# Hybrid decoder layer on eight cores: the receptance projection in PSUM bank 4, and three steps of an RWKV pass in other places

## The chip, the cores and the metric

The kernel runs on the 8 cores of one Trainium2 chip, the same program on every core. The time is device microseconds of the slowest core. A core has TensorE (PE: matmuls, and PEld for its weight loads), VectorE (DVE), ScalarE (ACT), GpSimd (POOL) and SyncE (SP, which issues most DMAs). Each engine works through its own instruction list in order and waits on semaphores for the others. Matmul results land in PSUM, which has 8 banks of 512 fp32 columns; DVE and ACT copy them out to SBUF.

## The reference, cut to what matters

One decoder layer over 1,024 prompt tokens and 8 sequences of 4 sample tokens: adaLN-modulated RMSNorm, one input projection, three mixers side by side (S5, RWKV-7, HGRN2), a gated merge, an output projection and a ConvFFN. The change lies in RWKV-7. For each of its 8 heads it computes

```
r, k, v, wd, ad, gd = split(p + (p_prev - p) * mu)        # p: projected input
decay = exp(-exp(-softplus(-(w0 + tanh(wd) @ w2)) - 0.5)); a = sigmoid(a0 + ad @ a2)
g  = sigmoid(gd) @ g2                                     # output gate
kk = k * k_k / norm(k * k_k);  k = k * (1 + (a - 1) * k_a)
s  = s * decay + (s @ -kk) (kk * a)^T + v k^T             # per token
y  = s @ r
y  = (groupnorm(y) * ln_w + ln_b + sum(r * k * r_k) * v) * g
```

The group norm needs the mean of y and then the mean of (y - mean)^2 over the 64 channels of a head.

## The kernel before

Activations lie channel by token: 128 partitions of channels, 1,032 columns of tokens (three column groups of 344). Every core computes the recurrences over all prompt tokens up to its own, and of its own 128 tokens the rest. The stages follow one another: adaLN and norm, input projections, S5 and HGRN2, then four **RWKV passes** (j = 0 to 3, two heads each), then the merge, the output projection and the FFN, whose weights stream in.

A pass handles 16 chunks of 64 tokens in matrix form. Its steps on PE, in program order, are: the products LA (`first_products`, banks 0 and 1, copied out by ACT) and KA (`products(j, 2, 2, ...)`, banks 2 and 3, masked by DVE); eight transposes `turned` in banks 4 and 7 (Bt, the second half of WX, Kt, Vt, copied out by ACT); a triangular inverse by doubling, whose levels l = 1 to 4 are each two products `yy` (copied out by ACT) and two products `zt` (merged by DVE's predicated copy, L2279, then transposed by DVE, L2250), and whose last level works on 32-wide blocks; U and X (`ux`, banks 0 to 3); the "window" products in banks 4 and 7; and a loop over the chunks (c = 1 to 15) that PE and DVE walk together, one carried state a step. At its end stand the group norm's two matmuls with `hones` (mean into bank 2, sum of squares into bank 3) and the output-gate matmul (bank 1).

Between these steps every engine does a piece of the **preparation of the next pass** (`beside`): PE projects key (k0, k1, k2), decay, rate, norm, receptance (r), value (v0, v1, v2) and bonus for pass j + 1; ACT copies them out and takes the functions; DVE mixes and multiplies them (`prep`: "k", "kk", "decay", "rate", "norm", "kp", "r", "a", "b", "bonus", "v"). "norm" puts the head sums of kk squared in banks 6, 7 and 5, which DVE copies out at L2096; "r" projects eight contraction tiles of 135 columns, four after level 3 and four after level 4, into bank 5; "a" makes A from KK, the reciprocal root (ACT's "root", L1641 and L1642) and WS; "b" makes B from it. In pass 3 there is no next pass, and PE computes the merge-gate tiles in those places instead (`gate_step`, banks 5 and 6 in turn). ACT takes them out in `save_gate` (L1580), and the first of those waits until DVE has made all of pass 3's operands, since the gates are stored over the preparation's tiles.

Banks are handed on by `take` and `give`: PE waits before it writes a bank until its last reader has counted. All order is the program's; no planner is in it. DVE ends a pass with C1 = y - mean, "bonus", the first level of the next inverse (`first_level`, which waits for ACT's copies of LA), PV = variance + eps (L2361), "v", and the normalised, gated y, after which `rw_done` counts. ACT takes the square of C1 (L1756), copies LA, and takes the root of PV (L1764, L1765); in the next pass it waits for `rw_done` before it writes WX, which shares its place with C1 and PV.

Every matmul of the kernel has the line of the helper `mm`, L658, or of `turn`, L662; plain DVE products have L1843 and L1846, ACT's plain copies L1442, and the DVE step that only raises a semaphore L2075.

Of the kernel before, what the change touches and what calls it, by code (L numbers as in the profile page):

```python
# [21 lines left out]
P = 128  # L22
# [85 lines left out]
def trunk(nc, I, O):  # L108
# [5 lines left out]
    with ctx:  # L114
# [311 lines left out]
        def prep_bank(j, b):  # L426

            return b if j else 6 if b == 7 else 7

        def both_banks(b):  # L430

# [208 lines left out]
        def _(pe):  # L640
# [3 lines left out]
            def take(*banks):  # L644

                for b in banks:
                    for name, n in last_read.get(b, ()):
                        pe.wait_ge(sem(name), n)
# [302 lines left out]
            def project(j, w, b, cols, reader, lo, hi):  # L951

                if lo == 0:
                    take(b)
                for k in range(lo, hi):
                    m = mm(pb[b][:, 0:cols.stop - cols.start], w[:, k, :], hT[:, k, cols], k == 0, k == KT - 1)
                if hi == KT:
                    m.then_inc(sem("proj_done"), 1)
                    give(reader, b)
# [7 lines left out]
            def prep(j, part, lo, hi):  # L967

                pair = slice(P * j, P * (j + 1))
                groups = range(lo, min(hi, G))  # L970
                r, key, val = (wslot(index[("rkv", j)], 1024 * q, 8, 128) for q in range(3))
                if part[0] == "k":
                    if part == "k0" and lo == 0:
                        arrived(index[("rkv", j)])
                    g = int(part[1])
                    project(j, key, prep_bank(j, (5, 6, 5)[g]), gcol(g), "k_ev", lo, hi)
                elif part == "decay":
                    pe.wait_ge(sem("lora_ready"), 2)
                    pe.wait_ge(sem("lora_in"), 32)
                    over_groups(j, Lwa[:, 0, pair], Lx, "lora_ev", groups)  # L980
                elif part == "rate":
                    over_groups(j, Lwa[:, 1, pair], Lx, "lora_ev", groups)
                elif part == "norm":
                    pe.wait_ge(sem("prep_fn"), 2 * j + 1)
                    over_groups(j, hones[:], Zn, "sums_ev", groups)
                elif part == "r":
                    project(j, r, prep_bank(j, 5), slice(O0 - 1, O0 + NO), "zr_ev", lo, hi)
                elif part == "bonus":
                    b = prep_bank(j, 6)
                    pe.wait_ge(sem("prep_made"), made(j, "bonus"))  # L990
                    take(b)
                    mm(pb[b][:, 0:WN], hones[:], Rc).then_inc(sem("sums_done"), 1)
                    give("sums_ev", b)
                else:
                    g = int(part[1])
                    project(j, val, prep_bank(j, (6, 5, 6)[g]), gcol(g), "v_ev", lo, hi)

            def beside(j, part, lo=0, hi=KT):

                if j < 3:  # L1000
                    prep(j + 1, part, lo, hi)
                else:
                    first, n, of = GATES_BESIDE[part]
                    for step_ in range(n * KT * lo // of, n * KT * min(hi, of) // of):
                        gate_step(first + step_ // KT, step_ % KT)
# [54 lines left out]
            def first_products(j):  # L1060

                pe.wait_ge(sem("prep_made"), made(j, "ab"))
                products(j, 1, 0, "la_done", "la_ev")
                if j in (1, 2):
                    beside(j, "k1", 0, 4)

            first_products(0)
            prep(0, "bonus", 0, KT)
            for j in range(4):
# [38 lines left out]

                pe.wait_ge(sem("prep_made"), made(j, "kp"))
                products(j, 2, 2, "ka_done", "ka_ev")  # L1110
                if j in (1, 2):
                    beside(j, "k1", 4, 8)
                else:
                    beside(j, "k0", 4 if j else 0, 8)
                    beside(j, "k1")
# [215 lines left out]
                take(3)  # L1331
                mm(pb[3][:, 0:WN], hones[:], SQ).then_inc(sem("post_done"), 1)
                give("post_ev", 3)
                take(1)
                mm(pb[1][:, 0:WN], Lw[:, P * j:P * (j + 1)], Lx[:, WIN]).then_inc(sem("post_done"), 1)
                give("post_ev", 1)
            for step_ in range(2 * (NC - KT - 1), KT * (3 * KT - after_pairs)):
                gate_step(after_pairs + step_ // KT, step_ % KT)

# [92 lines left out]
        def _(act):  # L1432
# [164 lines left out]
            def prep(j, part):  # L1597
                base = G + (2 * G + 1) * j
                if part[0] in "kv":

                    if j and part == "k0":
                        act.wait_ge(sem("prep_made"), 5 * j - 1)
                    if j and part == "v0":
                        act.wait_ge(sem("prep_made"), 5 * j)
                    g = int(part[1])
                    act.wait_ge(sem("proj_done"), base + g + 1 + (G + 1 if part[0] == "v" else 0))
                    for m in in_place(Zk if part[0] == "k" else Zv)(g, pb[prep_bank(j, ((5, 6, 5) if part[0] == "k" else (6, 5, 6))[g])], ACT.Copy):
                        pass
                    m.then_inc(sem(part[0] + "_ev"), 1)
                elif part == "decay":  # L1610
                    for g in range(G):
                        act.wait_ge(sem("sums_done"), 10 * j + g + 1)
                        nc.scalar.activation(WS[:, gcol(g)], pb[prep_bank(j, (6, 7, 5)[g])][:, 0:GW], ACT.Sigmoid,
                                             bias=par("rw_w0", j)).then_inc(sem("lora_ev"), 1)
                elif part == "rate":
                    for g in range(G):
                        act.wait_ge(sem("sums_done"), 10 * j + G + g + 1)
                        nc.scalar.activation(AS[:, gcol(g)], pb[prep_bank(j, (6, 7, 5)[g])][:, 0:GW], ACT.Sigmoid,
                                             bias=par("rw_a0", j)).then_inc(sem("lora_ev"), 1)
                elif part == "square":  # L1620
                    act.wait_ge(sem("prep_sums"), 3 * j + 1)
                    nc.scalar.activation(Zn, KK, ACT.Square).then_inc(sem("prep_fn"), 1)
                elif part == "exps":
                    PC = sets[j % 2][5]
                    if j:
                        nc.scalar.preload_act_table_set("natural_log_exp_and_others")
                    act.wait_ge(sem("prep_sums"), 3 * j + 2)
                    nc.scalar.activation(C2, CW[:, WIN], ACT.Exp, scale=-C_DECAY).then_inc(sem("decays"), 1)
                    nc.scalar.activation(PC[:, 0:NC], CW[:, RCH - 1:TP:RCH], ACT.Exp, scale=-C_DECAY).then_inc(sem("decays"), 1)
                    nc.scalar.activation(PC[:, NC:], CW[:, TP + LS - 1::LS], ACT.Exp, scale=-C_DECAY).then_inc(sem("decays"), 1)  # L1630
                    act.wait_ge(sem("decays"), 5 * j + 3)
                    nc.scalar.activation(CW, CW, ACT.Exp, scale=C_DECAY).then_inc(sem("decays"), 1)
                    nc.scalar.activation(WS, WS, ACT.Exp, scale=-C_DECAY).then_inc(sem("decays"), 1)
                elif part == "r":
                    act.wait_ge(sem("proj_done"), base + G + 1)
                    b = prep_bank(j, 5)
                    copy(Zr[:, O0 - WB:1 + WP], pb[b][:, 0:1 + NQ])
                    copy(Zr[:, 2 + WP:2 + WP + LS], pb[b][:, 1 + NQ:1 + NO]).then_inc(sem("zr_ev"), 1)
                elif part == "root":
                    act.wait_ge(sem("prep_sums"), 3 * (j + 1))  # L1640
                    step(nc.scalar.activation(Zn, Zn, ACT.Ln, scale=2.0 ** 30))  # L1641
                    nc.scalar.activation(Zn, Zn, ACT.Exp, scale=-0.5).then_inc(sem("prep_fn"), 1)  # L1642
# [186 lines left out]
        def _(dve):  # L1829
# [438 lines left out]
            for j in range(4):  # L2268
# [7 lines left out]
                for l in range(1, LAST):  # L2276
                    for s in range(2):
# [4 lines left out]
                dve.wait_ge(sem("zt_done"), level_at(j, LAST, 0))  # L2282
                step(v.copy_predicated(XT[:, :, 32:64], m_lt[:, LAST, 32:64].bitcast(words).unsqueeze(1).to_broadcast([P, UN, 32]),
                                       unit32(2)), "zt_ev")
                beside(j, "r")
                dve.wait_ge(sem("ux_done"), 2 * j + 2)
                step(v.tensor_copy(UX[:, 8:16, :], both_banks(2)), "ux_ev_d")

# [6 lines left out]
                                m_ar[q, 1, :].unsqueeze(1).unsqueeze(1).to_broadcast([64, 2, 2 - i, RCH]), MUL),  # L2295
                             "dve_step" if i or not hh else "window_ev")

                beside(j, "a", "b")

                def carry(c):  # L2300
                    step(v.tensor_scalar(Sb[:, c, :], pb[2 + c % 2][:, col64(c // 2)], PC[:, c:c + 1], None, MUL), "s_ready")  # L2301
# [53 lines left out]
                step(stt(C1, pb[2][:, 0:WN], -1.0 / 64, y, MUL, ADD), "post_ev")  # L2355
                told("gn_ready")
                beside(j, "bonus")
                if j < 3:
                    first_level(j + 1)
                dve.wait_ge(sem("post_done"), 3 * j + 2)  # L2360
                step(v.tensor_scalar(PV, pb[3][:, 0:WN], 1.0 / 64, GN_EPS, MUL, ADD), "post_ev")  # L2361
                told("gn_ready")
                beside(j, "v")
                dve.wait_ge(sem("gn_fn"), 2 * (j + 1))
                step(tt(C1, C1, PV, MUL))
# [151 lines left out]
```

## Time and profile before

| | |
|---|---|
| time, median of 3 runs | 903.78 us (899.24 to 906.78) |
| profiled execution, time | 897.85 us |
| its span on the slowest core (core 1) | 896.0 us; the 8 cores 880.1 to 896.0 |
| busy PE / PEld / DVE / ACT / POOL | 797.5 / 612.9 / 478.9 / 247.9 / 75.3 us |
| chain that ended last | PE 71%, DVE 15%, DMA 7%, ACT 3%, issue 2% |
| the four RWKV passes | about 335.5 to 707 us from the span's start |

A run's time is taken around the whole execution; the profiled one is 1.85 us longer than its span. Times in the rows below count from the span's start. A row of the timeline gives the start, the duration, the engine and line, the operation, what it writes and reads with the shape, how many instructions were merged into it, and in square brackets how long the engine stood idle before and what released it. A matmul in fp32 shows as two instructions.

### The profile page before, as it was taken

Reading aid. Unit: us, or ns where it says so; the run is one execution under the profiler, and the core shown is the slowest. Engines: PE = TensorE matmul, PEld = TensorE weight load, DVE = VectorE, ACT = ScalarE, POOL = GpSimd, SP = SyncE. Lnnn points to the kernel's source line nnn. Section 1 sums busy time; section 2 is a strip of 40 time slices with the busy share of each in tenths; the row PEclk is TensorE's granted clock in tenths of the full one; section 3 lists DMA queues with packets and bytes.
Section 4 is the critical chain, followed back from the end, with each engine's and each line's share of the span. In section 5 each row is a group of like instructions: output and inputs, shape, how many; then the busy total and the mean of one; then the engine's idle time right before and its main releaser. Section 6 shows DMA issues by size and latency. Waiting matters only on the chain.

```text
span 896.0 us, 21934 instructions; the slowest of 8 cores (880.1 to 896.0 us)
## 1 busy us (share of the span) xinstructions
PE 797.5 (89%) x9588; PEld 612.9 (68%) x9588; DVE 478.9 (53%) x1098; ACT 247.9 (28%) x530; POOL 75.3 (8%) x217
## 2 busy tenths in 40 slices
PE   4698799989899689799989988997999797999996
PEld 3255566665455457665777567756998796999995
DVE  0448999954167854664675458466134235333335
ACT  3331102040232325401541046203411201322223
POOL 7004970000000000000000000000000000000000
PEclk9789788888779879899999999898999998899998
DMA  8951104032452550002000200002624399899900
GB/s 258 309 171 38 57 0 107 1 101 72 153 188 101 188 148 1 2 3 71 7 2 3 95 7 2 2 23 82 226 105 143 96 285 298 264 286 295 301 19 29
DMA packets 69551, 101.67 MB, mean 113 GB/s; under 512 B 2896, under 2 KB 41424, under 8 KB 69456
## 3 DMA queue, kind: packets, MB, share of 16 engines
q1 hardware_dynamic: 67008, 96.88, 33.8%
q10 hardware_dynamic: 2448, 3.39, 1.3%
q8 instruction: 76, 1.25, 0.6%
q14 instruction: 19, 0.16, 0.1%
HBM read 98.99 MB, written 1.27 MB: 112 GB/s over the span
## 4 chain that ended last, share of the span: by engine, by line
PE 71%; DVE 15%; DMA 7%; ACT 3%; issue 2%; SPq 1%; DVEq 0%; ACTq 0%
PE ps L658 69%; DMA W<-in_w_ada 7%; DVE arena L1843 3%; PE ps L662 2%; DVE arena L2250 1%; DVE mixer L1843 1%; DVE arena L1846 1%; DVE arena L2279 1%; DVE xo L1846 1%; DMA W<-in_w_in 1%; DVE Y L1843 1%; DVE Y L1846 1%; ACT arena L1442 1%; DVE Y L2096 1%; DVE hT L1843 1%
## 5 line engine op out<-in xcount | busy, mean ns | idle before, releaser
L658 PE MATMUL ps<-hT,W 128*128 128x134 f32 (+2 forms) x1520 | 361.7, 389 | 16.3 <-DVE Y L2096 11.6
L658 PEld LDWEIGHTS ps<-hT,W 128*128 128x128 f32 x1520 | 239.4, 201 | 89.4 <-DVE Y L2096 12.0
L658 PEld LDWEIGHTS ps<-arena 64*64 64x64 f32 (+3 forms) x6088 | 181.2, 137 | 93.8 <-issue 57.4
L658 PE MATMUL ps<-arena 64*64 64x64 f32 (+6 forms) x6088 | 217.7, 231 | 26.2 <-DVE arena L2361 5.9
L1442 ACT ACTIVATE arena<-ps 128x512 f32<-128x512 f32 (+9 forms) x188 | 85.4, 480 | 259.3 <-PE ps L658 247.4
L658 PE MATMUL ps<-hT,arena 128*128 128x134 f32 x896 | 108.0, 283 | 4.6 <-DVE hT L2401 4.6
L658 PEld LDWEIGHTS ps<-hT,arena 128*128 128x128 f32 x896 | 106.7, 195 | 5.2 <-issue 4.2
L1846 DVE SCALAR_TENSOR_TENSOR arena<-arena,PAR 128x134 f32<-128x134 f32 x88 | 31.5, 358 | 77.0 <-ACT arena L1810 74.6
L1843 DVE TENSOR_TENSOR arena<-arena 128x200 f32<-128x200 f32 (+13 forms) x84 | 43.2, 514 | 41.1 <-PE ps L658 37.7
L633 POOL COPY arena<-arena 128x4 f32<-128x4 f32 x22 | 4.1, 187 | 597.1 <-DMA arena<-in_conv_state 597.1
L2279 DVE COPY_PREDICATED arena<-mixer,ps 128x512 f32<-128x512 uint32 x32 | 23.5, 733 | 45.2 <-PE ps L658 44.6
L658 PE MATMUL ps<-W,arena 128*32 128x512 f32 x192 | 33.6, 833 | 12.5 <-DMA W<-in_w_ada 12.5
L2301 DVE TENSOR_SCALAR arena<-ps,arena 128x64 f32<-128x64 f32 x64 | 18.1, 284 | 36.0 <-PE ps L658 35.0
L1843 DVE TENSOR_TENSOR hT<-arena 128x134 f32<-128x134 f32 (+1 forms) x38 | 18.8, 496 | 31.2 <-ACT arena L1487 29.6
L1526 ACT ACTIVATE arena<-ps 128x344 f32<-128x344 f32 x18 | 8.2, 457 | 79.0 <-PE ps L658 79.0
L2250 DVE STREAM_TRANSPOSE arena<-arena 128x512 f32<-128x512 f32 x40 | 28.5, 712 | 1.4
L662 PE MATMUL ps<-ident,arena 128*128 128x128 f32 x144 | 20.3, 288 | 9.2 <-DVE flag L1976 8.9
L662 PEld LDWEIGHTS ps<-ident,arena 128*128 128x128 f32 x144 | 18.0, 150 | 12.8 <-DVE flag L1976 9.1
L658 PE MATMUL ps<-arena,ones 128*128 128x344 f32 x48 | 16.1, 501 | 11.9 <-ACT arena L1479 11.9
L1533 ACT ACTIVATE arena<-ps 128x344 f32<-128x344 f32 (+1 forms) x12 | 5.5, 456 | 75.8 <-PE ps L658 75.8
L658 PEld LDWEIGHTS ps<-W,arena 128*32 128x32 f32 x192 | 6.0, 129 | 25.8 <-DMA W<-in_w_ada 14.0
L1843 DVE TENSOR_TENSOR arena<-arena,mixer 128x64 f32<-128x64 f32 (+3 forms) x42 | 19.7, 468 | 4.9 <-ACT arena L1442 3.6
(238 smaller groups left out, 666.3 us busy)
## 6 DMA issues: line engine op xcount, KB each, us to landing
W<-in_w_ada SPq DMA_DIRECT2D x12, 2048.0 KB, 10.2
W<-in_w_in SPq DMA_DIRECT2D x8, 2048.0 KB, 9.3
arena<-in_w_up SPq DMA_DIRECT2D x16, 1024.0 KB, 9.4
arena<-in_w_down SPq DMA_DIRECT2D x8, 1024.0 KB, 7.2
W<-in_w_in SPq DMA_DIRECT2D x13, 512.0 KB, 7.7
W<-in_w_up SPq DMA_DIRECT2D x6, 1024.0 KB, 9.6
arena<-in_w_out SPq DMA_DIRECT2D x2, 2048.0 KB, 12.9
W<-in_w_down SPq DMA_DIRECT2D x3, 1024.0 KB, 6.8
```

What stands on the lines that cost most here:

```text
L633: pool.tensor_copy(u[:, :, NQ:NQ + 2], cvs[:, :, p, :]).then_inc(sem("u_in"), 1)
L658: return nc.tensor.matmul(out, lhsT, rhs, start=start, stop=stop, skip_group_check=True)
L662: return nc.tensor.transpose(out, in_, ident[0:n, 0:n])
L1442: return nc.scalar.activation(out, in_, ACT.Copy)
L1526: yield nc.scalar.activation(dst[:, gcol(g)], bank[:, 0:GW], fn)
L1533: yield nc.scalar.activation(prompt[:, g * GW:g * GW + n], bank[:, 0:n], fn)
L1843: return v.tensor_tensor(out, a, b, op)
L1846: return v.scalar_tensor_tensor(out=out, in0=a, scalar=s, in1=b, op0=op0, op1=op1)
L2096: step(v.tensor_scalar(Zn[:, gcol(g)], pb[prep_bank(j, (6, 7, 5)[g])][:, 0:GW], 1e-24, None, MAX), "sums_ev")
L2250: step(v.transpose(in_row(X, s), in_row(XT, s)), "x_ev")
L2279: step(v.copy_predicated(XT[:, units(s), :], eight(m_lt[:, l, :].bitcast(words)), by_unit(2 + s)), "zt_ev")
L2301: step(v.tensor_scalar(Sb[:, c, :], pb[2 + c % 2][:, col64(c // 2)], PC[:, c:c + 1], None, MUL), "s_ready")
```

## The change

The receptance projection for passes 1 to 3 goes into bank 4 instead of bank 5, and ACT reads it there. On DVE the step "a" moves from behind the window products to ahead of the copy of UX. At the end of a pass PE runs the matmul of the sum of squares ahead of the first half of the next pass's k1 projection (which `first_products` held until now), and DVE computes PV ahead of `first_level`. The output-gate matmul of passes 0 to 2 moves behind the KA products of the next pass; that of pass 3 stays.

```diff
+        def r_bank(j):
+            return 4 if j else prep_bank(0, 5)
...
-                    project(j, r, prep_bank(j, 5), slice(O0 - 1, O0 + NO), "zr_ev", lo, hi)
+                    project(j, r, r_bank(j), slice(O0 - 1, O0 + NO), "zr_ev", lo, hi)
...
                 products(j, 1, 0, "la_done", "la_ev")
-                if j in (1, 2):
-                    beside(j, "k1", 0, 4)
+
+            def output_gate(j):
+                take(1)
+                mm(pb[1][:, 0:WN], Lw[:, P * j:P * (j + 1)], Lx[:, WIN]).then_inc(sem("post_done"), 1)
+                give("post_ev", 1)
...
                 products(j, 2, 2, "ka_done", "ka_ev")
+                if j:
+                    output_gate(j - 1)
...
                 mm(pb[3][:, 0:WN], hones[:], SQ).then_inc(sem("post_done"), 1)
                 give("post_ev", 3)
-                take(1)
-                mm(pb[1][:, 0:WN], Lw[:, P * j:P * (j + 1)], Lx[:, WIN]).then_inc(sem("post_done"), 1)
-                give("post_ev", 1)
+                if j < 2:
+                    beside(j + 1, "k1", 0, 4)
+                if j == 3:
+                    output_gate(j)
...
-                    b = prep_bank(j, 5)
+                    b = r_bank(j)
                     copy(Zr[:, O0 - WB:1 + WP], pb[b][:, 0:1 + NQ])
...
-                beside(j, "r")
+                beside(j, "r", "a")
                 dve.wait_ge(sem("ux_done"), 2 * j + 2)
                 step(v.tensor_copy(UX[:, 8:16, :], both_banks(2)), "ux_ev_d")
...
-                beside(j, "a", "b")
+                beside(j, "b")
...
                 beside(j, "bonus")
-                if j < 3:
-                    first_level(j + 1)
                 dve.wait_ge(sem("post_done"), 3 * j + 2)
                 step(v.tensor_scalar(PV, pb[3][:, 0:WN], 1.0 / 64, GN_EPS, MUL, ADD), "post_ev")
                 told("gn_ready")
+                if j < 3:
+                    first_level(j + 1)
                 beside(j, "v")
```

## Rows read from the trace of the kernel before

**Rows 1.** Waits of PE, 335 to 616 us: total us, times, longest.
```profile
PE ps L658 <- DVE Y L2096: 11.6, 3, 3.9
PE ps L658 <- DVE arena L2361: 3.4, 2, 1.7
PE ps L658 <- DVE arena L1843: 3.1, 3, 1.0
```

**Rows 2.** Timeline of pass 1, levels 2 to 4 of the inverse.
```profile
451.27 3.81 PEld L658 LDWEIGHTS ps<-arena 64*64 64x64 f32 x128 [0.48 <-issue]
...
463.00 1.05 ACT L1633 ACTIVATE Y<-Y 128x1032 f32<-128x1032 f32 x1
463.53 1.62 DVE L2096 TENSOR_SCALAR Y<-ps 128x344 f32<-128x344 f32 x3
465.20 1.19 PE L658 MATMUL ps<-hT,W 128*128 128x135 f32 x8 [3.87 <-DVE Y L2096]
...
466.77 0.17 DVE L1843 TENSOR_TENSOR arena<-arena,goes_on 128x7 f32<-128x7 f32 x1
...
471.00 0.74 DVE L2279 COPY_PREDICATED arena<-mixer,ps 128x512 f32<-128x512 uint32 x1 [4.06 <-PE ps L658]
```

**Rows 3.** Timeline of passes 0 and 2, the same predicated copy of level 4.
```profile
375.91 0.73 DVE L2279 COPY_PREDICATED arena<-mixer,ps 128x512 f32<-128x512 uint32 x1 [4.76 <-PE ps L658]
...
566.97 0.73 DVE L2279 COPY_PREDICATED arena<-mixer,ps 128x512 f32<-128x512 uint32 x1 [4.84 <-PE ps L658]
```

**Rows 4.** Windows: stretch, length, busy us of five engines, clock, DMA share, GB/s.
```profile
120.00:270.00 150.00, 141.02 (x1211) 88.51 (x1211) 95.54 (x167) 34.66 (x82) 9.83 (x12) 0.80 0.30 94
335.50:707.00 371.50, 337.31 (x5964) 264.54 (x5962) 202.71 (x447) 115.41 (x219) 0.00 (x0) 0.97 0.14 47
466.50:469.90 3.40, 3.40 (x69) 3.40 (x69) 0.37 (x3) 0.60 (x1) 0.00 (x0) 0.50 0.02 5
```

**Rows 5.** Timeline of pass 1, from ACT's root to the first chunk step.
```profile
471.51 1.06 ACT L1642 ACTIVATE Y<-Y 128x1032 f32<-128x1032 f32 x1
...
484.98 1.22 DVE L2287 COPY arena<-ps 128x1024 f32<-128x1024 f32 x1 [3.06 <-PE ps L658]
...
489.08 1.23 DVE L1846 SCALAR_TENSOR_TENSOR Y<-Y 128x1032 f32<-128x1032 f32 x1
...
490.35 1.43 DVE L1846 SCALAR_TENSOR_TENSOR arena<-Y 128x1024 f32<-128x1024 f32 x2
...
491.85 1.16 PE L658 MATMUL ps<-arena 64*64 64x64 f32 x64
...
496.35 0.33 PE L658 MATMUL ps<-arena 64*64 64x64 f32 x4 [1.04 <-DVE arena L1843]
```

**Rows 6.** Timeline, end of pass 0 and start of pass 1.
```profile
424.10 0.37 ACT L1756 ACTIVATE arena<-arena 128x200 f32<-128x200 f32 x1 [9.64 <-DVE flag L2075]
...
424.82 2.58 PE L658 MATMUL ps<-hT,W 128*128 128x344 f32 x8
...
426.25 0.73 DVE L2257 COPY_PREDICATED arena<-mixer,arena 128x512 f32<-128x512 uint32 x1 [1.78 <-ACT arena L1442]
...
429.78 1.16 PE L658 MATMUL ps<-arena 64*64 64x64 f32 x64 [1.70 <-DVE arena L2361]
...
436.24 1.09 ACT L1442 ACTIVATE arena<-ps 128x512 f32<-128x512 f32 x2 [1.22 <-DVE flag L2075]
...
437.36 1.04 PE L662 MATMUL ps<-ident,arena 128*128 128x128 f32 x8
```

**Rows 7.** Timeline, end of pass 2 and start of pass 3.
```profile
614.96 0.61 PE L658 MATMUL ps<-arena 128*128 128x200 f32 x2 [1.23 <-ACT arena L1442]
...
618.08 1.99 PE L658 MATMUL ps<-arena 64*64 64x64 f32 x64 [2.52 <-DVE arena L2361]
...
620.00 7.45 PE L658 MATMUL ps<-hT,W 128*128 128x134 f32 x48
...
622.79 0.28 ACT L1580 ACTIVATE Y<-ps 128x134 f32<-128x134 f32 x1 [2.58 <-DVE flag L2075]
```

## The prediction

> **What bounds the kernel now.** The chain that ended last is mostly PE, so the question is where PE stands still inside the four RWKV passes. The table of busy time by stretch says how much there is to win: over the passes PE works 337.31 of 371.50 us, so 34.2 us are idle, at a granted clock of 0.97 on average [rows 4]. The list of PE's waits then says on what. In passes 0 to 2 it stands 11.6 us on L2096, DVE's copy of the norm sums, in three waits of 3.9; 3.4 us on L2361, PV, in two; and 3.1 us on plain DVE products, in three [rows 1]. The timeline around each of the three shows which instruction waits, and what would bind next. The change touches all three: bank 4 the first, the order at the end of a pass the second, "a" the third. Behind the passes everything is released by PE's last gate tiles and `rw_done`, so what the passes gain moves the merge and the FFN with their weight loads forward as a block.
>
> **Bank 4: the wait on the norm copies.** PE has finished level 3 at 465.20 - 3.87 = 461.33 and could start r, but r's bank 5 still holds the third group of norm sums. DVE reads those only after its level 3 transposes, from 463.53 to 465.15, so r starts at 465.20 [rows 2]. Level 4's products stand behind r on PE. Bank 4's last reader is ACT's copy of Vt, a whole inverse earlier, so the wait goes. What is late next? r takes 1.19 us, to 462.5. A product of level 4 takes 3.81 / 4 = 0.95 us (the row holds four of them). The first `yy` ends at 463.5, the second, behind the transpose that ends at 463.53, at 464.5. ACT comes free at 463.00 + 1.05 = 464.05 and needs about 0.55 for each copy (half of the 1.09 for two in rows 6), so both are out by 465.2, and the `zt` end near 465.7 and 466.6. DVE, however, has "norm" and "kp" to do until 466.77 + 0.17 = 466.94, and only then takes its predicated copy of level 4. So DVE becomes the bound of this stretch, and the gain is exactly the time it idled before that copy: 4.06 us in pass 1 [rows 2], 4.76 and 4.84 in passes 0 and 2 [rows 3]. Sum: **13.66 us**. PE still waits for the level 4 transposes, a little longer than now. The wait that moved, the window products on ACT's copy of r in bank 4, costs nothing: ACT copies r right behind its root, which ended at 471.51 + 1.06 = 472.57, and the window products come after those that the UX copy at 484.98 waited for [rows 5]. Queued behind ACT's r copy is only the copy of the last level, whose products come later still.
>
> Why is the gain over 3.87? The granted clock. Behind the stall PE ran at 0.50, its level of 1.2 GHz, for 466.5 to 469.9 [rows 4]. Had PE to run its level 4 products at half speed all the same, r would end at 463.5, the second `yy` at 467.3 and the first `zt` at 469.2: about 1.8 us gained instead of 4.06, and 2.5 in the other two, 6.8 in all. I take the full clock, because the wait that remains is under half of the one that came ahead of that stretch. 6.8 stays as the lower end.
>
> **"a" ahead of the UX copy.** DVE idles 3.06 us before the copy [rows 5]. "a" costs 1.23 + 1.43 and some gaps, 2.7 us in all, and fits; the root it needs ended at 472.57, 9 us before. The UX copy, the mask of the window and PE's next products into banks 2 and 3, which are queued behind it, stay in time. Ahead of the chunk loop DVE then has only "b" to do, so the first carry and the sum that makes Gm come up to 2.7 us earlier. Gm needs the block of products that ends at 491.85 + 1.16 = 493.01 and about 1.22 us (a copy of as many columns, L2287): 494.2. PE wants it at 496.35 - 1.04 = 495.3. The whole wait of 1.04 goes, in three passes: **3.1 us**. If "a" ran late it would be 0.
>
> **End of passes 0 and 1.** The sum of squares goes ahead of four k1 steps. ACT's square is ready at 424.10 + 0.37 = 424.47, and PE starts k1 at 424.82, so the matmul does not wait there either [rows 6]. PV is then done near 425.8, before `first_level` may start at 426.25, which waits for ACT's copies of LA: PV in front of it costs nothing. k1 takes 2.58 us more, and KA no longer waits for PV: PE gains 1.70. The gate matmul, now behind KA, finds LA copied long ago. But part is given back soon. ACT's copies of WX wait for `rw_done` at 436.24, which comes only about 0.5 earlier, the time that PV took between `first_level` and "v". PE's next transposes need the bank of the first of those copies, free at 436.24 - 0.5 + 0.55 = 436.3, where PE would be at 437.36 - 1.70 = 435.7. So 1.07 us of each pass stays: **2.1 us** in two. Ends: 0 and 3.4.
>
> **End of pass 2.** Here PE waits 1.23 us for LA before the gate matmul and 2.52 for PV before KA [rows 7]; both go, and the gate tiles could start 3.9 us earlier. Yet after the second tile the third needs bank 5, which ACT empties at 622.79, after 2.58 us of waiting until DVE has finished "v". That comes about 0.5 earlier, as above, at 622.3, and the copy takes 0.28. Two tiles are then left, at the pace of the row 7.45 x 32 / 48 = 5.0 us, until 627.5; they ended at 627.45 before. So I take **0**: one idle time of nearly 5 us instead of two. Ends: 3.9 gained if the copy were not the bound, 1.7 lost if another 3.4 us of half clock follow.
>
> **Sum:** 13.66 + 3.1 + 2.1 + 0 = 18.9 us off the profiled execution's 897.85: 879.0. The median of the runs shown is 903.78, which is 5.9 above it; the same gain makes it **885**.
>
> **The rivals.**
> Half clock stays: 6.8 + 3.1 + 2.1 = 12.0, so 892. For it: the half clock came at this place, and the longer idle times in passes 0 and 2 [rows 3] say that it held longer there. Against it: the stall itself goes. Chance 0.10.
> The wait is only passed on: r starts early, but level 4 waits for something else until its present time. What would remain is "a" and the end of the passes, 3.1 + 2.1 = 5.2, so 898.6. ACT's copies of `yy` stand behind the decay functions and could do this if those came 4 us later; the row that ends at 464.05 speaks against it. Chance 0.07.
> The change doesn't do what it says: bank 4's last reader is after all late, or "a" waits for its root and holds the UX copy. Then 13.66 or 3.1 fall away, and the time is between 888 and 899; the rows of the root and of DVE's idle time leave 9 us of room. Chance 0.03.
> Slower, a lower clock in the whole stage: PE was granted 0.80 in 120 to 270 us, where it was 94% busy with 128-row matmuls, against 0.97 in the passes, 91% busy [rows 4]. A denser pass stage could be held there. It would cost 337.31 x (0.97 / 0.80 - 1) = 72 us if all of PE's time followed, and with 18.9 gained the time is 957; the change loses from a mean of 0.92 downwards, where 337.31 x (0.97 / 0.92 - 1) = 18.3 is about the gain. Against it: idle time falls by only a twentieth of the stage, and much of the work is 64 by 64. Chance 0.03. The Trainium skill, "TensorE: Matmul & The Clock Gate", section "Seeing it yourself", says that a current limiter takes a die to 13/16 of its clock once three of its cores run dense matmuls. By that rule all eight cores in denser passes would give the 957; the trace agrees with it in the early stage and not in the passes, where the same eight cores held 0.97.
>
> **How the numbers follow.** The forecast, 885, has 0.77. Its ends: without any of the end-of-pass gains and with 1.7 lost, 888.7; with 3.4 and 3.9, 879.7; the runs shown scatter by up to 4.5 around their median, and the half clock reaches 892. That makes 877 to 893, which leaves out the passed-on wait, the failed change, the slower case and a little scatter. A measurement of this kernel tells about 1%, 9 us, from no change. Faster by over 1%: the forecast and the half clock, and part of the failed change, 0.88. Within: the passed-on wait and the rest, 0.09. Slower: 0.03.
>
> **What would show it.** PE's wait on L2096 should be gone, DVE's idle time before the level 4 copy too, and a PE wait of 1 to 2 us on the transposes L2250 left; no half clock in passes 0 to 2. The wait of 1.04 on Gm should be gone, with "a" lying in DVE's idle time before L2287. KA of passes 1 and 2 should not wait, the third transposes should, by some 0.6, on ACT. In pass 3 one PE wait of nearly 5 us on ACT's first gate copy should stand where two stood. I am wrong if DVE still idles before the level 4 copy, or if the granted clock of the passes falls below 0.95.

## The result, and the profile after

The changed kernel takes 892.04 us in the median (888.72 to 892.61), beside 903.78 for the kernel before, the median that the forecast starts from. The ratio on record is 0.9889, with a 95% interval of 0.9852 to 0.9926: faster by about 10 us (the two medians alone differ by 11.7), where 18.9 were forecast. Executions in which some cores of one die ran clearly longer than the others are left out of every comparison; where too few were left, no ratio is given, and cores that ran so in a profile (0 and 1 in two of them) are left out of its means.

The page of the profile after says what the page before said: mostly PE. It is the page's span, its busy times and its chain of waits by engine:

```profile
span 889.9 us, 21934 instructions; the slowest of 8 cores (875.7 to 889.9 us)
...
PE 801.5 (90%) x9588; PEld 614.1 (69%) x9588; DVE 479.0 (54%) x1098; ACT 247.6 (28%) x530; POOL 75.4 (8%) x217
...
PE 73%; DVE 15%; DMA 6%; ACT 3%; issue 2%; SPq 0%; DVEq 0%; ACTq 0%
```

The lines of the kernel moved by a few: `mm` is L662 now, `turn` L666, the norm copy L2107, the predicated copy of a level L2290, its transpose L2261, PV L2370, the gates L1591. PE's waits in passes 0 to 2 on core 0, the slowest (total us, times, longest):

```profile
PE ps L662 <- DVE arena L2261: 5.1, 3, 1.7
PE ps L662 <- DVE arena L2312: 2.7, 6, 0.9
PE ps L662 <- DVE Y L1854: 2.3, 3, 0.9
PE ps L666 <- ACT arena L1453: 1.3, 2, 0.6
```

The three waits on the norm copy and the three on Gm [rows 1] are not there any more; the 1.7 on the transposes of level 4 is new. So far it went as forecast. What a pass then costs depends on the core. Here is pass 1 of the changed kernel on core 5 and on core 0. A pass is taken, here and below, from DVE's first block transpose of its inverse (L2261) to that of the next pass (the columns of rows 4: stretch, length, busy us of five engines, granted clock, DMA share, GB/s):

```profile
418.05:507.11 89.06, 85.10 (x1488) 61.64 (x1487) 57.92 (x126) 31.14 (x58) 0.00 (x0) 1.00 0.08 27
...
426.45:518.64 92.19, 88.23 (x1488) 63.44 (x1487) 57.89 (x127) 31.11 (x58) 0.00 (x0) 0.96 0.08 26
```

Both run the same 1488 matmul instructions and stand idle for the same 3.96 us (length less PE's busy time). Core 5 has the full clock throughout, core 0 a mean of 0.96, and PE is busy for 3.13 us longer. The timeline of core 0 in pass 0, levels 3 to last, shows where:

```profile
370.03 1.62 DVE L2107 TENSOR_SCALAR Y<-ps 128x344 f32<-128x344 f32 x3
...
373.26 0.17 DVE L1854 TENSOR_TENSOR arena<-arena,goes_on 128x7 f32<-128x7 f32 x1
373.47 0.73 DVE L2290 COPY_PREDICATED arena<-mixer,ps 128x512 f32<-128x512 uint32 x1
...
376.56 1.20 PE L662 MATMUL ps<-arena 32*32 32x32 f32 x64 [1.71 <-DVE arena L2261]
...
377.69 2.14 PE L662 MATMUL ps<-hT,W 128*128 128x344 f32 x4
...
379.76 1.92 PE L662 MATMUL ps<-arena 32*32 32x32 f32 x64
...
381.61 4.28 PE L662 MATMUL ps<-hT,W 128*128 128x344 f32 x8
```

DVE goes from "kp" into the copy of level 4 without a pause, where it idled 4 to 5 us [rows 2, 3]. PE waits 1.71 for the transposes, and then runs slowly. The same four groups on core 5, behind the same wait:

```profile
371.30 1.20 PE L662 MATMUL ps<-arena 32*32 32x32 f32 x64 [1.71 <-DVE arena L2261]
372.43 1.42 PE L662 MATMUL ps<-hT,W 128*128 128x344 f32 x4
373.78 1.20 PE L662 MATMUL ps<-arena 32*32 32x32 f32 x64
374.91 2.58 PE L662 MATMUL ps<-hT,W 128*128 128x344 f32 x8
```

On core 0 the last three take 0.72, 0.72 and 1.70 us longer, 3.14 together. In pass 1 the difference between the cores was 3.13, so all of it lies here. The windows of core 0 give the granted clock there, once in each pass (the last of the four rows is the start of pass 3):

```profile
378.20:385.00 6.80, 6.80 (x74) 4.38 (x73) 2.90 (x10) 0.19 (x1) 0.00 (x0) 0.50 0.02 4
470.40:477.20 6.80, 6.80 (x73) 4.30 (x72) 3.05 (x11) 0.08 (x1) 0.00 (x0) 0.50 0.01 2
562.60:569.40 6.80, 6.80 (x73) 4.31 (x72) 3.04 (x11) 0.06 (x1) 0.00 (x0) 0.50 0.00 0
613.80:620.60 6.80, 5.32 (x24) 5.32 (x25) 3.86 (x12) 0.74 (x3) 0.00 (x0) 0.50 0.33 87
```

So the half clock (granted 0.50, which is 1.2 GHz) is back, at the last level of the inverse instead of level 4: 44 us behind the start of pass 1, where it came 39.5 behind it before [rows 4]. The stretches last 6.8 us, and in passes 0 to 2 PE is busy for the whole of each.

For the sum, passes 0 to 2 last 283.5 us on core 1 before and 273.7 on core 0 after, the slowest core of each profile: 9.8 gained. On core 5, which has no half clock there, they last 263.8: 19.7 gained on core 1, and 18.9 on the mean of the cores before, 282.7. Of the spans' difference, 6.1 us, the rest is that pass 0 starts 2.5 later (331.8 and 334.3) and that what follows pass 2 takes 1.2 longer (280.7 and 281.9).

### The profile page after: what moved, and what is told of

Same layout as the page of the kernel before. It is cut to its first block, busy times and chain, and to the rows that moved or that the text cites. A ratio compares the mean times of both kernels' runs of the same rounds, so it can differ in the third digit from the quotient of the medians.

```text
span 889.9 us, 21934 instructions; the slowest of 8 cores (875.7 to 889.9 us)
## 1 busy us (share of the span) xinstructions
PE 801.5 (90%) x9588; PEld 614.1 (69%) x9588; DVE 479.0 (54%) x1098; ACT 247.6 (28%) x530; POOL 75.4 (8%) x217
## 4 chain that ended last, share of the span: by engine, by line
PE 73%; DVE 15%; DMA 6%; ACT 3%; issue 2%; SPq 0%; DVEq 0%; ACTq 0%
PE ps L662 72%; DMA W<-in_w_ada 4%; DVE arena L1854 3%; DVE arena L2261 1%; PE ps L666 1%; DVE mixer L1854 1%; DVE arena L1857 1%; DVE xo L1857 1%; DVE arena L2290 1%; DMA arena<-in_xT 1%; DMA W<-in_w_in 1%; DVE Y L1854 1%; ACT arena L1453 1%; DVE Y L2107 1%; DVE hT L1854 1%
## 5 line engine op out<-in xcount | busy, mean ns | idle before, releaser
L662 PE MATMUL ps<-hT,W 128*128 128x134 f32 (+2 forms) x1520 | 367.4, 393 | 8.6 <-ACT Y L1591 6.8
L662 PEld LDWEIGHTS ps<-hT,W 128*128 128x128 f32 x1520 | 242.6, 203 | 83.6 <-issue 10.8
L662 PEld LDWEIGHTS ps<-arena 64*64 64x64 f32 (+3 forms) x6088 | 179.3, 136 | 87.2 <-issue 49.0
L662 PE MATMUL ps<-arena 64*64 64x64 f32 (+6 forms) x6088 | 216.0, 230 | 18.9 <-DVE arena L2261 5.1
L662 PE MATMUL ps<-hT,arena 128*128 128x134 f32 x896 | 107.8, 282 | 4.6 <-DVE hT L2412 4.6
L662 PEld LDWEIGHTS ps<-hT,arena 128*128 128x128 f32 x896 | 106.5, 194 | 5.0 <-issue 4.0
L662 PE MATMUL ps<-W,arena 128*32 128x512 f32 x192 | 32.3, 806 | 15.8 <-DMA W<-in_w_ada 15.8
L2290 DVE COPY_PREDICATED arena<-mixer,ps 128x512 f32<-128x512 uint32 x32 | 23.5, 733 | 32.9 <-PE ps L662 32.2
L666 PE MATMUL ps<-ident,arena 128*128 128x128 f32 x144 | 20.7, 291 | 10.4 <-DVE flag L1987 8.8
L2261 DVE STREAM_TRANSPOSE arena<-arena 128x512 f32<-128x512 f32 x40 | 28.5, 711 | 1.4
L666 PEld LDWEIGHTS ps<-ident,arena 128*128 128x128 f32 x144 | 17.8, 150 | 14.7 <-DVE flag L1987 9.0
L662 PE MATMUL ps<-arena,ones 128*128 128x344 f32 x48 | 16.9, 521 | 10.8 <-ACT arena L1490 10.8
L662 PEld LDWEIGHTS ps<-W,arena 128*32 128x32 f32 x192 | 5.9, 131 | 29.2 <-DMA W<-in_w_ada 17.2
L662 PEld LDWEIGHTS ps<-arena,ones 128*128 128x128 f32 x48 | 10.6, 223 | 16.6 <-issue 12.9
```

Source lines behind the costliest of these rows:

```text
L662: return nc.tensor.matmul(out, lhsT, rhs, start=start, stop=stop, skip_group_check=True)
L666: return nc.tensor.transpose(out, in_, ident[0:n, 0:n])
L2261: step(v.transpose(in_row(X, s), in_row(XT, s)), "x_ev")
L2290: step(v.copy_predicated(XT[:, units(s), :], eight(m_lt[:, l, :].bitcast(words)), by_unit(2 + s)), "zt_ev")
```

## The experiments

There were ten runs. The table has all of them, with the two kernels, as means over the cores of one profile each; the passes in which a stretch of half clock begins are counted on all cores (3 passes x 8 cores), and the last column is the ratio to the kernel before, timed beside it.

| kernel | passes 0 to 2 with half clock, of 24 | passes 0 to 2, us | pass 3 to the end, us | ratio [95%] |
|---|---|---|---|---|
| before | 24 | 282.7 | 280.8 | 1 |
| the change | 12 | 269.1 | 282.9 | 0.9889 [0.9852, 0.9926] |
| the change, again (e10) | 16 | 271.8 | 282.2 | 0.9896 [0.9858, 0.9934] |
| bank 4 alone (e1) | 16 | 273.8 | 281.7 | none |
| "a" alone (e2) | 24 | 280.3 | 280.5 | 0.9967 [0.9930, 1.0004] |
| pass end alone (e3) | 24 | 283.0 | 281.2 | 0.9992 [0.9956, 1.0027] |
| the change, old pass end (e8) | 18 | 271.5 | 282.2 | 0.9886 [0.9837, 0.9936] |
| the change, kp later (e4) | 0 | 261.4 | 281.2 | 0.9770 [0.9738, 0.9803] |
| the change, wait filled (e6) | 1 | 265.1 | 282.4 | 0.9800 [0.9759, 0.9841] |
| the change, gate wait (e5) | 8 | 267.0 | 277.2 | 0.9816 [0.9770, 0.9862] |
| kp later and gate wait (e7) | 1 | 261.2 | 275.3 | 0.9713 [0.9668, 0.9759] |
| before, norm wait filled (e9) | 2 | 278.2 | 279.0 | 0.9929 [0.9898, 0.9960] |

**Bank 4 alone**, in the kernel before:

```diff
-                    project(j, r, prep_bank(j, 5), slice(O0 - 1, O0 + NO), "zr_ev", lo, hi)
+                    project(j, r, r_bank(j), slice(O0 - 1, O0 + NO), "zr_ev", lo, hi)
...
-                    b = prep_bank(j, 5)
+                    b = r_bank(j)
```

> Only the receptance projection in bank 4; the other parts of the change undone. Two theories of why the change gained about 10 us instead of 18.9. Clock theory: every wait shrank by the forecast size, but the wait that is left in each pass (1.7 us on the level 4 transposes) still brings a half clock, and it now falls on work that PE is bound by, about 3.2 us for a stretch of 6.8 us. It expects PE's wait on the norm copies gone, DVE's idle time before the level 4 copy gone, half-clock stretches in passes 0 to 2 of some cores behind the last level, and 4 to 11 us off the time of before. Early-stage theory: the passes gain in full and the slow 0.81 clock ahead of them, on all eight cores in the profiled run after against four before, took the rest; it expects passes 0 to 2 shorter by 13.7 us on every core, and 13.7 off the time wherever the early stage is alike.

The norm wait goes and 1.7 us on the transposes come, three times, so bank 4 by itself makes both. Half clock stays in 16 of 24 passes. Its time has no ratio; two executions count, of 895.18 and 899.06 us. Pass 1 of core 0, one that has none:

```profile
420.27:511.44 91.17, 85.12 (x1488) 61.93 (x1487) 57.89 (x127) 31.13 (x58) 0.00 (x0) 1.00 0.08 27
```

Before, that pass took 95.2 on core 1: 4.0 less.

**"a" alone**, in the kernel before:

```diff
-                beside(j, "r")
+                beside(j, "r", "a")
...
-                beside(j, "a", "b")
+                beside(j, "b")
```

> Only the step a ahead of the UX copy. Both theories expect the wait of 1.04 us on Gm gone in three passes and nothing else moved, 3.1 us off. If the time does not move, that term was mis-sized, and PE only meets the next wait of the chunk loop.

The Gm wait goes, the norm waits stay (11.6 us in three). The passes are 2.4 us shorter, and the ratio 0.9967 is 3 us, but its interval takes in no change.

**The pass end alone**: the change, with the edits of the two runs above taken back.

```diff
-            return 4 if j else prep_bank(0, 5)
+            return prep_bank(j, 5)
...
-                beside(j, "r", "a")
+                beside(j, "r")
...
-                beside(j, "b")
+                beside(j, "a", "b")
```

> Only the end of a pass: sum of squares ahead of k1, PV ahead of the first level, output gate behind KA. Clock theory: 2.1 us gained at the ends of passes 0 and 1, and 1 to 3 lost at the start of pass 3, where one wait of 4.5 us with a half clock behind it stands in place of two waits of 1.2 and 2.5; in all between 2 off and 1 more. Early-stage theory: 2.1 off and nothing lost in pass 3.

No gain can be seen in the time or in the passes. The interval of the ratio reaches 4 us of gain, so the run says only that the term is small.

**The change with the old pass end**: the kernel before, with bank 4 and "a" ahead, both edits as shown.

> Bank 4 and the early a, with the old end of a pass. Clock theory: passes 0 and 1 lose the 2.1 us of the new end at most, pass 3 gains back the 2 us that its single long wait cost, so the time is that of the whole change within 2 us, 890 to 894. If the forecast's sizes of the new end were right, it is 2.1 slower, 894, and from pass 3's start as long as with the whole change.

The ratio is that of the whole change, 0.9886. Only a pass without half clock separates the two; pass 1 of core 2 here is one:

```profile
424.66:514.59 89.93, 84.90 (x1488) 61.83 (x1487) 57.91 (x126) 31.14 (x58) 0.00 (x0) 1.00 0.09 27
```

Beside it stand 91.17 with bank 4 alone and 89.06 with the whole change on core 5: "a" is worth 1.24 us a pass and the pass end 0.87.

**kp later.** In the changed kernel DVE's "kp" goes behind the copies of level 4, into the time in which it waits for PE's last level:

```diff
-                after_level = {1: ("decay",), 2: ("rate",), 3: ("norm", "kp"), 4: ()}
+                after_level = {1: ("decay",), 2: ("rate",), 3: ("norm",), 4: ("kp",)}
```

> The whole change, and on DVE the step kp (two products of 1,024 columns, 1.66 us) behind the level 4 copies instead of ahead of them, where DVE idles 5.3 us before the last level's copy. Both theories: the level 4 copies start 1.1 us earlier, PE's wait on the transposes falls from 1.7 to about 0.5, three passes gain 1.2 each. Clock theory: with the wait the half clock goes too, in passes 0 to 2 of all cores, so another 3.2 us in each pass of the cores that had it, and 8 to 12 us less than the whole change, about 882. Early-stage theory: only the 3.6 us, about 888.

The timeline of its slowest core, 6, in pass 0:

```profile
370.90 0.74 DVE L2290 COPY_PREDICATED arena<-mixer,ps 128x512 f32<-128x512 uint32 x1 [0.57 <-PE ps L662]
...
373.93 1.43 DVE L1854 TENSOR_TENSOR arena<-Y,arena 128x1024 f32<-128x1024 f32 x2
374.00 1.20 PE L662 MATMUL ps<-arena 32*32 32x32 f32 x64 [0.59 <-DVE arena L2261]
375.13 1.43 PE L662 MATMUL ps<-hT,W 128*128 128x344 f32 x4
```

"kp" starts as the transposes end. PE's wait falls from 1.71 to 0.59, and with it the half clock goes, on all cores in all three passes. Together these are 7.7 us shorter than with the change. The wait itself is 1.1 us shorter in each pass, which is 3.4 in three at most; the other 4.3 are put down to the clock.

**The wait filled.** Two matmuls whose result nobody reads stand in the 1.71 us wait of the changed kernel. Nothing comes earlier by them.

```diff
+                    if j < 3 and l == LAST - 1:
+                        take(5)
+                        w_ = wslot(index[("rkv", j + 1)], 2048, 8, 128)
+                        for k_ in range(2):
+                            mm(pb[5][:, 0:GW], w_[:, k_, :], hT[:, k_, gcol(1)])
```

> The whole change, and two matmuls of 344 columns on PE where it waits for the level 4 transposes, into bank 5, read by nobody: they fill some 1.3 of the 1.7 us of the wait and shorten no wait of any engine's result. Clock theory: the half clock goes from passes 0 to 2 though nothing comes earlier, passes 0 to 2 take the 264 us of the core that had no half clock, 5 less than the mean of 269, and the time is 5 to 8 us less than with the whole change, about 885. Rival (the half clock comes from the thin products of the inverse themselves, not from the wait): stretches of half clock stay where they were, 892 or a little more. If the fill takes longer than the wait, it costs up to 0.5 us a pass.

The timeline of core 0 in pass 0, and the window of the products behind the wait:

```profile
373.39 2.92 PE L662 MATMUL ps<-hT,W 128*128 128x135 f32 x14
...
376.87 1.20 PE L662 MATMUL ps<-arena 32*32 32x32 f32 x64 [0.56 <-DVE arena L2266]
378.00 1.42 PE L662 MATMUL ps<-hT,W 128*128 128x344 f32 x4
379.36 1.20 PE L662 MATMUL ps<-arena 32*32 32x32 f32 x64
380.49 2.58 PE L662 MATMUL ps<-hT,W 128*128 128x344 f32 x8
```

```profile
376.84:383.00 6.16, 6.13 (x141) 4.33 (x141) 2.09 (x8) 0.60 (x1) 0.00 (x0) 1.00 0.01 4
```

Work that is thrown away makes the kernel faster: 0.9800 against 0.9889, and the passes last 265.1 against 269.1. This is the run that settles the cause. The wait for DVE ends where it did (42.3 us behind the first block transpose of pass 0, which starts at 334.3 and 334.6), so no result comes earlier, and only the clock differs behind it. A single stretch of 3.4 us is left in 24 passes, and that at the end of a pass.

**The norm wait filled in the kernel before**, with five such matmuls into bank 4 behind level 3:

```diff
+                    if j < 3 and l == 3:
+                        take(4)
+                        w_ = wslot(index[("rkv", j + 1)], 2048, 8, 128)
+                        for k_ in range(5):
+                            mm(pb[4][:, 0:GW], w_[:, k_, :], hT[:, k_, gcol(1)])
```

> The kernel before, and five matmuls of 344 columns on PE where it waits for the norm copies behind level 3, into bank 4, read by nobody: some 3.2 of the 3.9 us of the wait are filled, and no result comes earlier but by the clock. Clock theory: the half clock behind that wait goes from passes 0 to 2 on all cores, a pass is shorter by the 1.5 us that a stretch of 3.4 us costs and by up to 3 where it lasted 6.8, passes 0 to 2 together 276 to 279 us instead of 282.7, and the time 4 to 7 us less than before. Rival (the clock follows the stage's thin products, not the wait): nothing moves.

The windows of core 0 (pass 1), and its timeline in pass 0:

```profile
423.08:516.74 93.66, 88.01 (x1498) 63.60 (x1497) 57.91 (x126) 31.20 (x58) 0.00 (x0) 1.00 0.08 26
```

```profile
363.76 3.16 PE L658 MATMUL ps<-hT,W 128*128 128x344 f32 x10
...
367.71 1.19 PE L658 MATMUL ps<-hT,W 128*128 128x135 f32 x8 [0.79 <-DVE Y L2101]
```

r still starts when DVE has copied the sums, and still the kernel gains 0.7%. So of the 95.19 us of pass 1 before, 1.53 were clock, and 2.49 (93.66 - 91.17) the wait itself.

**The gate wait.** At the start of pass 3 the first gate copy waits for DVE's "ab" instead of the later "v", and the fourth, the first that "v" is in the way of, takes over that wait:

```diff
-                if n == 0:
+                if n in (0, 3):
-                    act.wait_ge(sem("prep_made"), 20)
+                    act.wait_ge(sem("prep_made"), 20 if n else 19)
```

> The whole change, and ACT's first gate copy waits only until DVE has made A and B of pass 3, not its values; the fourth waits for the values (the first three gate tiles lie over the key's tile alone, the fourth over one that the values' mixing uses). Clock theory: in pass 3 PE's wait of 4.5 us on that copy falls below 1 us, the half clock behind it becomes shorter or goes, passes 0 to 2 stay as with the whole change (269 us on the mean of the cores, 274 where the half clock falls in all three), and the rest behind pass 3's start falls from 283 to about 278; 4 to 5 us less than the whole change, about 887. Rival: pass 3 is not on the path that sets the end, and only its own start moves; 892.

The timeline of its slowest core, 0, behind KA of pass 3:

```profile
603.87 0.46 ACT L1591 ACTIVATE Y<-ps 128x134 f32<-128x134 f32 x2
604.20 3.92 PE L662 MATMUL ps<-hT,W 128*128 128x134 f32 x32 [0.81 <-ACT Y L1591]
```

The wait is 0.81, and the two tiles behind it take 3.92 us. With the change the same place reads:

```profile
614.94 0.46 ACT L1591 ACTIVATE Y<-ps 128x134 f32<-128x134 f32 x2 [3.97 <-DVE flag L2086]
...
615.28 6.51 PE L662 MATMUL ps<-hT,W 128*128 128x134 f32 x32 [4.51 <-ACT Y L1591]
```

3.7 us of wait and 2.6 of clock; from pass 3 to the end the mean falls from 282.9 to 277.2.

**Both**, kp later and the gate wait, each with its edit as shown:

> The whole change with kp behind the level 4 copies and the early gate copy. Clock theory: both gains add, passes 0 to 2 at 261 us, from pass 3's start 277 to 279 instead of 281, about 878. Rival: the gate copy adds nothing, 882.

The ratio is 0.9713, with a half clock in one pass of 24: this version beats both kernels. Its two gains add up (in the passes 261.2, as with kp alone; behind them 275.3).

**The change once more**, without an edit, beside the norm wait filled and the kernel before:

> The whole change once more, timed beside the kernel before on one chip. Clock theory: passes 0 to 2 between 264 us on a core without half clock and 274 on one with 6.8 us in each pass, and a ratio to before between 0.984 and 0.992. Early-stage theory: where both kernels have the same early stage, a ratio near 0.979.

0.9896: the result stands. The half clock is in 16 passes of 24, again on some cores in every pass (0, 2 and 5) and on one (core 1) in none; that core's passes last 263.8, as those of core 5 did.

## Why the prediction was right and where it was not

**The step that failed** is in the term of bank 4: "I take the full clock, because the wait that remains is under half of the one that came ahead of that stretch." The wait that remains was of the size foreseen, 1.71 us, and the clock fell behind it all the same, in 11 passes of 24, and in 16 when the kernel ran again. The prediction had half clock only where it had seen it, at the products of level 4, and there it is gone. It did not ask what the new wait would bring behind itself. There a stretch of 3.4 us costs 1.5 (92.7 against 91.2 in pass 1 of bank 4 alone), as much as at the products of level 4 before. One of 6.8 costs 3.13, where it cost 2.2 to 2.4 before (pass 1 of cores 4, 6 and 7, 95.9 to 96.1, against 93.66 with the norm wait filled). The slowest core sets the time, and the slowest had 6.8 in all three passes: 273.7 - 263.8 = 9.9 us, of the 18.9 forecast.

**The other steps** of passes 0 to 2 held. Pass 1, step by step from core 1 before, which had a stretch of 3.4 us: 95.19, then at full clock 91.17 with bank 4 (4.02; forecast 4.06), 89.93 with "a" (1.24; forecast 1.04), 89.06 with the pass end (0.87; forecast 1.07). That is 6.13, and 6.17 was forecast. Their order of size is the forecast's, and so is the gain where no half clock comes, 18.9 to 19.7. These are single passes of single cores: in the time of whole runs neither "a" nor the pass end can be told from nothing (0.9967 and 0.9992), and bank 4 alone has no ratio.

**The rival "half clock stays"** gave 892, and 892.04 was measured. It had a chance of 0.10, which was too small. Yet its mechanism is not quite what happened: it let PE run the products of level 4 at half speed and so begin later, for 6.9 us lost. The loss came in another place, of another size, and from another wait. Half clock in the passes is common to the two; that they agree to the microsecond is luck.

**What was to be seen.** DVE's idle time before the copy of level 4 is gone on core 0 [rows 2, 3], the wait on L2261 is 1.7, and "a" fills DVE's idle time before the UX copy, which waits for PE afterwards. Gm waits for PE now, and not PE for it [rows 5]:

```profile
387.10 1.43 DVE L1857 SCALAR_TENSOR_TENSOR arena<-Y 128x1024 f32<-128x1024 f32 x2
...
390.57 1.22 DVE L2298 COPY arena<-ps 128x1024 f32<-128x1024 f32 x1 [2.04 <-PE ps L662]
...
398.74 1.23 DVE L1854 TENSOR_TENSOR arena<-ps,mixer 128x1024 f32<-128x1024 f32 x1 [0.92 <-PE ps L662]
```

At the end of pass 0, KA no longer waits for PV, and the third transposes wait 0.64, where "some 0.6" was forecast [rows 6]:

```profile
427.10 1.70 PE L662 MATMUL ps<-arena 64*64 64x64 f32 x66
...
435.17 1.09 ACT L1453 ACTIVATE arena<-ps 128x512 f32<-128x512 f32 x2 [2.49 <-DVE flag L2086]
...
435.82 1.15 PE L666 MATMUL ps<-ident,arena 128*128 128x128 f32 x8 [0.64 <-ACT arena L1453]
```

The mark that was missed is "no half clock in passes 0 to 2". The other, that the passes' clock should not fall below 0.95, held with 0.96, and was the wrong measure: 0.96 is what pass 1 of core 0 has while it loses 3.13 us.

**The start of pass 3.** One wait of nearly 5 us on the first gate copy stands there, 4.51, as foreseen, with 0.62 on PV left before KA [rows 7]. The two tiles behind it took 6.51, where the prediction had 5.0, since PE was granted 0.50 from 613.8 to 620.6. Still, taking the place at 0 is not refuted: half clock of 6.8 us followed before and after, the stretch from there to the end was 280.8 and 282.9 in the two profiles, the kernels with the old pass end range from 279.0 to 282.2 there, and those with the new one, the gate wait apart, from 281.2 to 282.9. So a loss of 1 to 2 us is likely, and can't be told from scatter. What the prediction did not see is that the bound it had named, ACT waiting for "v", could be taken away for 5.7 us.

**The other rivals.** The wait was not passed on, and nothing made bank 4 or "a" late. The slower one falls: all eight cores show a low clock from 120 to 270 us, 0.79 on core 0, and in passes 0 to 2 they show 0.96 to 1.00. The Trainium skill, "TensorE: Matmul & The Clock Gate", section "Seeing it yourself", has a whole die limited to 13/16 once three of its cores run dense matmuls. With the change all eight cores are granted 13/16 (0.8125) for most of the early stage, which agrees. In the profile before, cores 0, 1, 6 and 7 have it there and the other two of each die have not, and in the passes no core of either profile has it; there the measurement differs, and decides. The prediction had read its agreement from core 1 alone.

**That early stage as the cause** was weighed too. With the change all cores had 0.79 to 0.81 there, in the profile before four of eight (the others 0.92 and 0.93, by stretches of half clock alone), and pass 0 starts 4.9 us later on the mean. But the slowest cores had the low clock in both, and start only 2.5 later; and filling one wait in the passes, far behind that stage, gave back 0.9%. Which cores have it differs from profile to profile (all but 4 and 5 in e1, all but 2 and 3 in e7, all but 6 and 7 in e9). So it goes with the single execution, and the missing gain does not hang on it.

**Open** is which core gets the half clock. All 24 passes of the changed kernel have the 1.7 us wait at the transposes, and 11 have half clock behind it (the twelfth of the table has it at its end); so a wait of that length is needed for it (with 0.6 instead, in kp later, the wait filled and both, there is none at that place in 72 passes), but is not enough. What decides between the cores, no run here shows.

## What to carry to other kernels

Price a wait of the engine that sets the pace by its length and by the slow clock behind it, and don't stop at making it shorter: here 1.7 us was still too long, and 0.6, reached by moving work or by filling the wait, was short enough. When a wait goes, look what the next one is, and what runs right behind it. With several cores that must all finish, count the worst core's case, and compare single terms of a sum on cores and passes whose clock is the same.

## What was not expected of the hardware

On core 0 a wait of PE of 1.71 us, between 135-column products and 32 by 32 ones, was followed 1.6 us after its end by 6.8 us at half clock, and with 1.15 us more of matmuls in that wait it was not. The stretches come back at the same place in each pass: on core 0 at 378.2, 470.4 and 562.6, 92.2 apart, as long as the pass is with them; a neighbour with the same program and the same wait has none in 89.1. The Trainium skill, "TensorE: Matmul & The Clock Gate", section "HAM oscillation — how this bites in real kernels", tells of a matmul loop whose pause for data throws the clock back on each tile; the trace of core 0 agrees in kind, with the pause and the price measured here.
